# The tail of a hybrid attention and recurrence layer: attention norm, gate, weight split and merge by units of two heads

## The edit

The remainders of all weights are written by VectorE. The attention norm, gate, split and the merge work by units of two heads (128 of 512 columns), and each unit's joined product has a PSUM bank of its own (banks 6, 5, 0, 1), so that VectorE reads it there and not from a copy in SBUF (`oS`). The norm's ones matrix is replaced by one that holds 1/128. The first half of the first two output products is issued ahead of the last merged units. The sixteen matmuls without a reader go.

```diff
+UNIT_BANK = (6, 5, 0, 1)
-def lower_on_pool(m):
-    if m >= FIRST_TAIL:
-        return m - FIRST_TAIL in (2, 6, 8, 13)
-    return False
...
+            def attention_norm(u):
+                pe.wait_ge(o_copied, 2 + u)
+                pe.wait_ge(oroot_ready, 1 + u)
+                at = unit_columns(u)
+                mm(ps[2][:, at], mean_w[:], sq[:, at], start=True, stop=True).then_inc(oss_ready, 1)
+
+            def tail_product(what, u, k0=0, k1=KB):
...
+                for k in range(k0, k1):
+                    if first is not None and k % 2 == 0 and u < 2:
+                        pe.wait_ge(yl_ready, first + k // 2)
+                    both = src[:, k, :, :].rearrange("p a t -> p (a t)")
+                    mm(dst, both, split_buffer(m)[:, 0, k, :], start=(k == 0), stop=False)
+                    last = mm(dst, both, split_buffer(m)[:, 1, k, :], start=False, stop=(k == KB - 1))
...
-            for what, src, n in (("wba", yAL, 2), ("wo", mHL, 3)):
-                if what == "wo":
-                    keep_clock(16)
-                pe.wait_ge(yl_ready, n)
-                for u in range(4):
-                    product(what, u, lambda k: src[:, k, :, :].rearrange("p a t -> p (a t)"))
-                    if u > 0:
-                        join(what, u - 1)
-                join(what, 3)
+            tail_product("wba", 0)
+            join("wbh", 3)
+            tail_product("wba", 1)
+            join("wba", 0)
...
+            tail_product("wo", 0, 0, 4)
+            join("wba", 3)
+            tail_product("wo", 1, 0, 4)
+            tail_product("wo", 0, 4, KB)
+            tail_product("wo", 1, 4, KB)
+            tail_product("wo", 2)
+            join("wo", 0)
+            join("wo", 1)
+            tail_product("wo", 3)
+            join("wo", 2)
+            join("wo", 3)
...
+            def attention_branch(u):
+                at = unit_columns(u)
+                dve.wait_ge(oroot_ready, 2 + u)
+                link(v.reciprocal(root[:, at], root[:, at]))
+                link(v.scalar_tensor_tensor(yA[:, at], ps[UNIT_BANK[u]][:, 0:P], gAs[:, 0:1], root[:, at], ALU.mult, ALU.mult))
+                v.tensor_tensor(yA[:, at], yA[:, at], zg["zA"][:, at], ALU.mult).then_inc(y_ready, 1)
+
+            def merge(u):
+                at = unit_columns(u)
+                dve.wait_ge(joined, OWN.index(("wba", u)) + 1)
+                link(v.tensor_tensor(mT[:, at], ps[UNIT_BANK[u]][:, 0:P], zg["gA"][:, at], ALU.mult))
+                v.tensor_tensor(mT[:, at], mT[:, at], mH[:, at], ALU.add).then_inc(y_ready, 1)
...
+            tail_lo(3)
+            tail_lo(4)
+            tail_lo(5)
+            attention_branch(0)
+            tail_lo(6)
+            attention_branch(1)
+            attention_lower(0)
+            tail_lo(7)
+            attention_branch(2)
+            attention_lower(1)
+            tail_lo(8)
+            attention_branch(3)
+            attention_lower(2)
+            attention_lower(3)
+            tail_lo(9)
             own_wait(dve, "wbh")
             v.tensor_tensor(mH[:], ps[7], zg["gH"][:], ALU.mult).then_inc(own_free, 1)
...
+            tail_lo(10)
+            tail_lo(11)
+            merge(0)
+            tail_lo(12)
+            merged_lower(0)
+            merge(1)
+            tail_lo(13)
+            merged_lower(1)
+            merge(2)
+            merge(3)
+            merged_lower(2)
+            merged_lower(3)
+            tail_lo(14)
+            tail_lo(15)
```

More of the change, by code:

```diff
@@ L143 @@
 BEFORE = [max((m for m in range(n) if RAW[m] == RAW[n]), default=None) for n in range(len(UNITS))]
-def lower_on_pool(m):
-    what, u = UNITS[SPLIT[m]]
-    if m >= FIRST_TAIL:
-        return m - FIRST_TAIL in (2, 6, 8, 13)
-    return False
-LOWER = {True: [m for m in range(len(SPLIT)) if lower_on_pool(m)],
-         False: [m for m in range(len(SPLIT)) if not lower_on_pool(m)]}
 class Chain:
@@ L290, in hybrid_layer @@
         root = place("root", [P, HO], offset=KT + 18432)
-        oS = place("oS", [P, HO], offset=KT + 20480)
+        mean_w = place("mean_w", [P, P], offset=KT + 20480)
         assert top[0] <= nc.sbuf_usable_end, (top[0], nc.sbuf_usable_end)
@@ L306, in hybrid_layer @@
         raw_in = [sem(f"raw_in{i}") for i in range(RING + 2)]
[L307 removed]
+        hi_ready, lo_ready = sem("hi_ready"), sem("lo_ready")
         plain_used, gacc_ready = sem("plain_used"), sem("gacc_ready")
@@ L371, in lo_wait @@
         def lo_wait(eng, m):
-            pool = lower_on_pool(m)
-            eng.wait_ge(lo_pool if pool else lo_dve, LOWER[pool].index(m) + 1)
+            eng.wait_ge(lo_ready, m + 1)
         def split_wait(eng, m):
@@ L384, in split_wait, with unit_columns, unit_blocks @@
                 eng.wait_ge(prod_ready, OWN.index((what, u)) + 1)
+        def unit_columns(u):
+            return slice(u * HO // 4, (u + 1) * HO // 4)
+        def unit_blocks(u):
+            return slice(2 * u, 2 * u + 2)
         def own_wait(eng, what):
@@ L483, in join @@
                     for cb in range(2):
-                        j = 2 * u + cb
                         for part in range(2):
-                            last = mm(ps[6][:, j * TOK:(j + 1) * TOK],
+                            last = mm(ps[UNIT_BANK[u]][:, cb * TOK:(cb + 1) * TOK],
                                       prod_v[:, o % 2, (2 * cb + part) * P:(2 * cb + part + 1) * P], c["sel"],
@@ L492, in join @@
                     pe.wait_ge(mod_final, 4)
+                elif (what, u) == ("wba", 0):
+                    pe.wait_ge(y_ready, 1 + 4)
                 elif u == 0:
-                    pe.wait_ge(own_free, FINISHED.index(what))
-                dst = ps[6 if (what, u) == ("wo", 3) else 7]
+                    pe.wait_ge(own_free, FINISHED.index("wba" if what == "wo" else what))
+                if what == "wba":
+                    for cb in range(2):
+                        last = mm(ps[UNIT_BANK[u]][:, cb * TOK:(cb + 1) * TOK], prod[:, o % 2, cb * P:(cb + 1) * P],
+                                  c["sel"], start=True, stop=True)
+                    last.then_inc(joined, 1)
+                    return
+                dst = ps[2 if (what, u) == ("wo", 3) else 7]
                 for cb in range(2):
@@ L740, in _, with scan_norm @@
                     weights_T(d - 1)
[L742 to L750, removed]
+            def scan_norm():
+                pe.wait_ge(o_copied, 1)
+                pe.wait_ge(mean_ready, 1)
+                mm(ps[2], mean_w[:], sq[:], start=True, stop=True).then_inc(oss_ready, 1)
+            def attention_norm(u):
[4 more added lines that the diff above has]
+            def tail_product(what, u, k0=0, k1=KB):
+                src, first = {"wbh": (yHL, None), "wba": (yAL, 2), "wo": (mHL, 6)}[what]
+                o = OWN.index((what, u))
+                m = split_index(what, u)
+                if k0 == 0:
+                    lo_wait(pe, m)
+                    pe.wait_ge(prod_copied, o - 1)
+                    if (what, u) == ("wbh", 0):
+                        pe.wait_ge(yl_ready, 1)
+                dst = ps[3 + o % 2][:, 0:UC]
+                for k in range(k0, k1):
[4 more added lines that the diff above has]
+                    last = mm(dst, both, split_buffer(m)[:, 1, k, :], start=False, stop=(k == KB - 1))
+                if k1 == KB:
+                    last.then_inc(prod_ready, 1)
             pe.wait_ge(sum_copied, KB)
@@ L763, in _ @@
                 if d == 5:
-                    norm_sums(0)
-            for u in range(4):
-                attention_values(u)
-                if u > 0:
-                    join("v", u - 1)
-            join("v", 3)
[L771 to L777, removed]
-            join("wbh", 3)
-            for what, src, n in (("wba", yAL, 2), ("wo", mHL, 3)):
-                if what == "wo":
-                    keep_clock(16)
-                pe.wait_ge(yl_ready, n)
-                for u in range(4):
-                    product(what, u, lambda k: src[:, k, :, :].rearrange("p a t -> p (a t)"))
-                    if u > 0:
-                        join(what, u - 1)
-                join(what, 3)
+                    scan_norm()
+            attention_values(0)
+            attention_values(1)
+            join("v", 0)
+            attention_values(2)
+            join("v", 1)
+            attention_norm(0)
+            attention_values(3)
+            join("v", 2)
+            attention_norm(1)
+            tail_product("wbh", 0)
+            join("v", 3)
+            attention_norm(2)
+            tail_product("wbh", 1)
+            join("wbh", 0)
+            attention_norm(3)
+            tail_product("wbh", 2)
+            join("wbh", 1)
+            tail_product("wbh", 3)
+            join("wbh", 2)
+            tail_product("wba", 0)
+            join("wbh", 3)
+            tail_product("wba", 1)
+            join("wba", 0)
+            tail_product("wba", 2)
+            join("wba", 1)
```

(149 more changed lines are left out.)

4 lines of the change are left out of this document (1 added, 3 removed).

## What the kernel has to compute

```python
def _rms(u, gain):
    y = u * rsqrt(mean(u * u, axis=-1) + EPS)       # per head, 128 values
    return y * gain

def _merge(h, W, o_attn, o_hgrn, lam_init, subln_g, hgrn_g, w_ba, w_bh, w_o):
    ya = (_rms(o_attn, subln_g) * (1 - lam_init)) * silu(h @ attn_z)
    yh = _rms(o_hgrn, hgrn_g) * silu(h @ hgrn_z)
    g_a, g_h = split(sigmoid(h @ merge_gate))
    return (g_a * (ya @ w_ba) + g_h * (yh @ w_bh)) @ w_o
# output: x + gate * _merge(...)
```

## The kernel as it stood

| What | Value |
|---|---|
| Time, median of 3 | 526.0 us |
| Profiled execution, its own time | 528.24 us |
| Profiled execution, span of its slowest core | 526.7 us |
| Spans of the other cores | 520.1 to 526.1 us |
| PE busy | 478.5 us (91%) |
| DVE busy | 335.1 us (64%) |
| ACT busy | 239.9 us (46%) |
| POOL busy | 93.3 us (18%) |
| Mean granted TensorE clock, slowest core | 0.971 |

### Its profile

The page is one execution under the profiler, slowest core; times in us unless marked ns, Lnnn a source line. Parts: engine busy times, 40 slices in busy tenths (PEclk is TensorE's granted clock), DMA queues, the critical chain, the costliest instruction groups (busy, mean ns, idle before and its releaser), DMA issues.

```text
span 526.7 us, 8818 instructions; the slowest of 8 cores (520.1 to 526.7 us)
## 1 busy us (share of the span) xinstructions
PE 478.5 (91%) x3224; PEld 428.2 (81%) x3224; DVE 335.1 (64%) x488; ACT 239.9 (46%) x334; POOL 93.3 (18%) x84
## 2 busy tenths in 40 slices
PE   0797489799999999999999999998999999989777
PEld 0775369688989888989999999996888888879767
DVE  1477997577776799778485757475654212486864
ACT  2576834734425453364073544265332202557651
POOL 0200420000000000000459772324000000034230
PEclk9998689989999999999999999999999999989898
DMA  7999328845544645457505050500225052877950
GB/s 219 308 273 272 102 70 246 234 126 182 153 137 129 193 121 160 125 183 215 160 2 161 1 161 1 161 0 2 67 94 161 18 162 81 247 230 206 266 169 21
DMA packets 80697, 76.60 MB, mean 145 GB/s; under 512 B 1360, under 2 KB 79632, under 8 KB 80656
## 3 DMA queue, kind: packets, MB, share of 16 engines
q1 hardware_dynamic: 80656, 76.05, 48.3%
HBM read 75.79 MB, written 0.26 MB: 144 GB/s over the span
## 4 chain that ended last, share of the span: by engine, by line
PE 69%; DVE 10%; DMA 6%; issue 5%; ACT 4%; SPq 3%; POOL 1%; DVEq 0%; ACTq 0%; POOLq 0%
PE PS L434 14%; PE PS L435 14%; PE PS L436 14%; PE PS L447 5%; PE PS L448 5%; DMA wraw_more<-w_mod 5%; DVE wsplit L1086 3%; SPq L414 3%; PE PS L515 3%; PE PS L499 2%; ACT wsplit L808 2%; PE PS L716 2%; PE PS L579 2%; PE PS L531 2%; PE PS L578 2%
## 5 line engine op out<-in xcount | busy, mean ns | idle before, releaser
L1086 DVE TENSOR_TENSOR wsplit<-wraw,wsplit 128x2048 fp32r<-128x2048 f32 (+1 forms) x57 | 114.9, 2024 | 43.8 <-ACT wsplit L808 42.8
L808 ACT ACTIVATE wsplit<-wraw 128x2048 fp32r<-128x2048 f32 (+1 forms) x58 | 97.3, 1679 | 16.4 <-DMA wraw<-w_in 9.6
L434 PE MATMUL PS<-hT,wsplit 128*128 128x512 f32 (+1 forms) x192 | 71.3, 372 | 6.8 <-DVE wsplit L1086 6.5
L435 PE MATMUL PS<-hT,wsplit 128*128 128x512 f32 (+1 forms) x192 | 69.7, 363 | 0.0
L436 PE MATMUL PS<-hT,wsplit 128*128 128x512 f32 (+1 forms) x192 | 69.5, 362 | 0.0
L434 PE MATMUL PS<-wsplit,hT 128*128 128x256 f32 x192 | 55.3, 288 | 0.0
L436 PE MATMUL PS<-wsplit,hT 128*128 128x256 f32 x192 | 54.3, 283 | 0.0
L435 PE MATMUL PS<-wsplit,hT 128*128 128x256 f32 x192 | 54.3, 283 | 0.0
L447 PE MATMUL PS<-wsplit,hown 128*128 128x256 f32 x192 | 47.2, 285 | 3.2 <-DVE wsplit L1086 3.2
L434 PEld LDWEIGHTS PS<-hT,wsplit 128*128 128x128 f32 x192 | 37.3, 194 | 13.3 <-issue 8.2
L448 PE MATMUL PS<-wsplit,hown 128*128 128x256 f32 x192 | 46.1, 280 | 0.0
(11 more groups left out here) (253 smaller groups left out, 1045.0 us busy)
## 6 DMA issues: line engine op xcount, KB each, us to landing
wraw<-w_in SPq DMA_DIRECT2D x35, 1024.0 KB, 6.5
wraw<-w_mod SPq DMA_DIRECT2D x10, 1024.0 KB, 10.0
wraw<-w_f SPq DMA_DIRECT2D x8, 512.0 KB, 4.3
wraw<-w_b SPq DMA_DIRECT2D x8, 512.0 KB, 4.2
xt<-tokens SPq DMA_DIRECT2D x3, 1024.0 KB, 12.3
wraw<-w_br_hgrn SPq DMA_DIRECT2D x3, 1024.0 KB, 7.4
wraw<-w_br_attn SPq DMA_DIRECT2D x3, 1024.0 KB, 6.4
wraw<-w_out SPq DMA_DIRECT2D x3, 1024.0 KB, 7.4
```

Of the source, the lines that this page charges most:

```text
L434: mm(dst, xh, yh, start=first, stop=False)
L435: mm(dst, xh, yl, start=False, stop=False)
L808: f(split_buffer(m)[:, 0, :, 0:w], wraw[RAW[n]][:, :, 0:w], ACT.Copy).then_inc(hi_ready, 1)
L1086: v.tensor_tensor(s[:, 1, :, 0:w], wraw[RAW[n]][:, :, 0:w], s[:, 0, :, 0:w].bitcast(F32), ALU.subtract).then_inc(lo_dve, 1)
```

## A guess before measuring

The prediction took VectorE to become the limit in the tail, with TensorE waiting at two borders. It summed 526 - 5 (VectorE's stretch) - 3 (after 512 us) = 518 us, range 512 to 523.5 us.

## Timing with the edit

About level: a run takes 0.4% more time than it did.

The changed kernel took 528.1 us (median of 8 runs), the kernel before 525.9 us beside it: the ratio is 1.004, 95% interval 1.0021 to 1.006. (Two of the eight runs had a lower clock on one die and took 545 and 546 us; the ratio leaves such runs out.) A gain of 8 us was forecast; the kernel became slightly slower. The profiled execution's slowest core (core 6) spans 527.4 us.

What follows compares the result with a forecast made beforehand.

Steps and rivals of the forecast that it cites:

- VectorE's stretch from 479 us becomes 5 us shorter: Tail, 479 to 512 us: VectorE needs about 28 us of work, so at most 5 of the 33 us can go.
- The last stage becomes 3 us shorter: After 512 us: half the output product starts on the first merged heads, saving some 3 of 15 us.
- GpSimd's help costs VectorE about as much as it gives (6.9 us against 5.8 us): Tail: three splits add 6.9 us to VectorE; stretched operations and one split beside GpSimd give back 5.8 us.
- Dropping the sixteen matmuls costs little: Last 15 us: little is lost, since even with these matmuls the granted clock was only 0.88.
- The strongest way to the other side: the clock falls and VectorE's strict order holds every product back, 530 us: Last 30 us: many short waits lower the clock, VectorE's ordered queue delays products, gain eaten, 530 us; no separate chance.

## Afterwards

### Why the prediction was wrong

The main cause of the measured outcome is the place of one operation in VectorE's queue, and by it a late load. In the changed kernel VectorE's queue holds the gate of the recurrence branch ahead of the remainder (the lower half of the split weights) of `wba` unit 2. The gate waits 5.1 us for the last `wbh` join (the matmul that turns the last product of the recurrence branch). That join is late because ScalarE copies the product of `wbh` unit 2 only 6.2 us after it is finished, and TensorE's queue stands still for this copy. The remainder frees the buffer of output unit 2, so its load is issued 37.8 us into the tail (counted from the first attention value product); ScalarE's split waits for this load, a finished product stands behind the split, and the merged heads are ready 4.0 us later than before. With the gate moved behind two remainders, and nothing else changed, the load was issued at 31.8 us, and the kernel took 0.996 of the time before (0.9941 to 0.9978) against 1.004 (1.0021 to 1.006). That the gate's place cost this is shown by the exchange; that it did so mainly through the load is read from the chain of waits, since no run moved the load alone. The merge of the first heads stood behind the gate too.

- *VectorE's stretch from 479 us becomes 5 us shorter.* This step failed. Its sum was nearly right: about 28 us of work were forecast up to the merged heads, 26.8 us were measured. But they took 36.65 us, not 28, and the kernel before had needed 32.8 us. The prediction took the busy time as the time that the stretch would take. It did not go through the new order of the queue, which puts an operation with a long wait ahead of one on which a load depends. Nor did the 5 us come with the order mended: with the gate moved the stretch took 33.2 us, with five of ScalarE's copies early 32.6 us, for 26.8 and 26.9 us of work.
- *The last stage becomes 3 us shorter.* Right: from the merged heads to the end it took 14.9 us before and 11.75 us after. The output products have begun by then: 8.4 us of TensorE's work is left in that stage and not 11.25 us.
- *GpSimd's help costs VectorE about as much as it gives (6.9 us against 5.8 us).* Right. With the four splits put back on GpSimd the changed kernel took 1.0045 of the time before, no less than without: VectorE lost 9.2 us of splits there, and three of its operations beside GpSimd's splits grew by 8.5 us.
- *Dropping the sixteen matmuls costs little.* Borne out as far as the interval goes: with them back the kernel took 1.0012 (0.9989 to 1.0035), and the granted clock of the last 15 us was 1.00, yet it was no faster than before. They may be worth some 1.5 us here, about a third of what moving the gate gave. The clock did fall after each idle time of TensorE (0.74 and 0.73 in the two windows after 494 us, 0.90 and 1.00 before), to the lower of its two levels (1.2 and not 2.4 GHz), where a matmul of a product took 0.21 us and not 0.12 us; but the kernel with the gate moved had 0.78 from 492 to 510.5 us and was faster all the same.
- *The strongest way to the other side: the clock falls and VectorE's strict order holds every product back, 530 us.* This is what happened, in a narrower form: the order held back two remainders and, by the first of them, a load, and the merge behind them. The prediction tied it to the falling clock, gave it no chance of its own, and left it out of its range of 512 to 523.5 us.

The obvious reading of the trace after, TensorE idle for 4.3 us in front of a copy, is not the cause by itself. It stands at 4.3 us in the kernel with the gate moved, which is as fast as the one with the copies moved. What it cost, it cost by way of the gate and what stood behind it, as far as these runs show.

Even with the order mended the gain is 0.4 to 0.6%, 2 to 3 us, and not the 8 us forecast: on the slowest cores the merged heads then come 47 to 48 us into the tail, no earlier than before (47.1 us), so the gain is about that of the last stage. With all five copies early VectorE had no gap of over 0.3 us from 483 to 505 us, and after it the chain was the load of output unit 2, ScalarE's split of it and an upper half of the merge behind that split. Handing four splits back to GpSimd there brought the load no earlier (32.5 us against 32.7 us). An earlier issue is not an equally earlier arrival: with the gate moved the load was issued 6.0 us earlier in the tail, and ScalarE could begin its split only 2.5 us earlier, still after a wait of 2.3 us. Whether that split can stand behind the upper halves, and what an additional buffer for the load would bring, was not tried; this part stays open.

### What to carry to other kernels

When steps are cut into units, write down each engine's new queue in order and mark, for every operation with a long wait, what stands behind it. What frees the buffer of the next load belongs ahead of such a wait, however idle the engine looks. And price an idle time of the busiest engine by an experiment: here the kernel that kept 4.3 us of it was as fast as those without, once nothing needed stood behind the gate.

### What the runs showed of the hardware

Two-input operations of VectorE whose inputs both lie in SBUF did not run beside GpSimd's split; they ended just behind it. With the splits on GpSimd and the copies early, an operation of 0.29 us that began at 483.17 us ended at 486.37 us, GpSimd's split at 486.22 us; another took 4.22 us and ended at 505.61 us, GpSimd's at 505.46 us. It works both ways: GpSimd's split of 6.24 us there, where its splits take 4.6 us in the kernel before, began while VectorE was writing a remainder (479.47 to 481.76 us), and 481.76 + 4.5 is where it ended. A reciprocal (one input, 0.95 us) and an operation that reads one input from PSUM (0.35 us) ran beside the same split without being stretched. The profile shows this time as busy, not as a wait, so the busy share of VectorE hides it. The two operations of 2.67 and 2.82 us in the profile before are the same thing: each ended 0.55 us after a split of GpSimd (490.89 against 490.34 us, 510.24 against 509.69 us). The Trainium skill (SBUF — State Buffer, "SBUF: two separate sides") says that the two engines share a pair of ports under an exclusive lock that is held for a whole instruction; these rows agree with it.
